# Routing and gate groups of a PEER layer: remainders on VectorE alone, fixed fill points, and gate groups from block 41 on

### What does this kernel compute?

```python
def peer(x, w_query, sub_keys_1, sub_keys_2, expert_u, expert_v):
    qh = (xt @ w_query).reshape(T, PEER_HEADS, PEER_KEY_DIM)
    s1 = jnp.einsum('thd,nd->thn', qh[..., :half], sub_keys_1)
    s2 = jnp.einsum('thd,nd->thn', qh[..., half:], sub_keys_2)
    v1, i1 = lax.top_k(s1, 16)          # 8 heads, 128 sub-keys each
    v2, i2 = lax.top_k(s2, 16)
    cand = v1[..., :, None] + v2[..., None, :]
    top_s, top_j = lax.top_k(cand, 16)  # 128 experts per token, of 16384
    gate = softmax(top_s)
    ...
        a = gelu(einsum('cd,ced->ce', xc, expert_u[ec]))
        return einsum('ce,ced->cd', gc * a, expert_v[ec])
```

### What was edited?

Three things change together. GpSimd makes no remainders any more; VectorE makes all of them. The list of step numbers goes; a remainder is made at fixed places of the routing: none in the sub-key searches of the first tile, 5 in its `route`, 2 in each of the eight sub-key searches of the second tile, 15 in its `route`. And `NROUTE`, `NTURN` and `N0` go from 29, 30 and 33 to 36, 37 and 41, with the 64 gate groups spread over blocks 41 to 123 instead of 33 to 123.

```diff
-N0 = 33
-NROUTE = 29
-NTURN = 30
-FILL_AT = (54, 55, 57, 66, 68, 68, 76, 79, 79, 86, 89, 89, 97, 99, 99, 106, 109, 109, 119, 120, 120, 123, 124,
-           124, 127, 128, 129, 130, 131,)
+N0 = 41
+NROUTE = 36
+NTURN = 37
-POOL_LOW = range(5, 26, 3)
-GROUP_AT = [N0 + g * (123 - N0) // 63 for g in range(GN)]
+GROUP_AT = [N0 + g * 21 // 16 for g in range(GN)]
...
-            for c in POOL_LOW:
-                pool.wait_ge(u_hi, c + 1)
-                nc.gpsimd.tensor_tensor(u_rest_of(c), u_raw(c), hi[:, c % UH, :].bitcast(F32), ALU.subtract
-                                        ).then_inc(u_lo_pool, 1)
             pool.wait_ge(table_ready, 1)
...
-                if c in POOL_LOW:
-                    pe.wait_ge(u_lo_pool, pool_lows(c))
-                else:
-                    pe.wait_ge(u_lo, c + 1 - pool_lows(c))
+                pe.wait_ge(u_lo, c + 1)
...
             def fill(n=1):
                 for _ in range(n):
                     c = filled[0]
-                    if c not in POOL_LOW:
-                        dve.wait_ge(u_hi, c + 1)
-                        v.tensor_tensor(u_rest_of(c), u_raw(c), hi[:, c % UH, :].bitcast(F32), ALU.subtract).then_inc(u_lo, 1)
+                    dve.wait_ge(u_hi, c + 1)
+                    v.tensor_tensor(u_rest_of(c), u_raw(c), hi[:, c % UH, :].bitcast(F32), ALU.subtract).then_inc(u_lo, 1)
                     filled[0] += 1
...
-            def top16(jobs):
+            def top16(jobs, fills):
                 for o in (0, 8):
                     for vals, _, s in jobs:
                         did(v.max(vals[:, o:o + 8], s))
-                    pace()
+                    if o and fills > 2:
+                        fill()
                     settle()
                     for vals, idx, s in jobs:
                         did(v.max_index(idx[:, o:o + 8], vals[:, o:o + 8], s))
-                    pace()
+                    if fills:
+                        fill()
                     if o == 0:
                         settle()
                         for vals, _, s in jobs:
                             did(v.match_replace(s, vals[:, 0:8], s, TAKEN))
-                        pace()
+                        if fills > 2:
+                            fill()
                     settle()
...
-                    pace()
-                settle()
-                top16([(tv[:, hh, :], ti[:, hh, :], cand[:, hh, :]) for hh in range(PH)])
+                if t:
+                    fill()
+                settle()
+                top16([(tv[:, hh, :], ti[:, hh, :], cand[:, hh, :]) for hh in range(PH)], 4 * t)
...
-                    pace()
+                    if t or part and h0:
+                        fill()
                     settle()
                     did(v.tensor_tensor(eqh, eqh, cande[:, h0:h1, 0:n].unsqueeze(2).to_broadcast([P, nh, HK, n]), ALU.mult))
-                    pace()
+                    if t or part and h0:
+                        fill()
                     settle()
                     did(v.tensor_reduce(tfp, eqh, AX_X, ALU.add))
-                    pace()
+                    fill()
...
-                pace()
+                if t:
+                    fill()
...
             for b in range(0, 2 * PH, 2):
-                subkey_tops(1, b)
+                subkey_tops(1, b, 2)
             route(1)
```

More of the change, by code:

```diff
@@ L332, in peer_layer_kernel @@
         u_hi, u_lo, v_hi, v_lo = sem("u_hi"), sem("u_lo"), sem("v_hi"), sem("v_lo")
-        u_lo_pool = sem("u_lo_pool")
         pe_h, gelu_done, pre_gated, gated = sem("pe_h"), sem("gelu_done"), sem("pre_gated"), sem("gated")
@@ L366, in u_rest_of @@
             return lo[:, b, :] if b < 4 else hi[:, 3, :]
-        def pool_lows(c):
-            return sum(b <= c for b in POOL_LOW)
         def v_slot(c):
@@ L1582, in top16, with subkey_tops @@
                             did(v.match_replace(s, vals[:, 0:8], s, TAKEN))
-                        pace()
+                        if fills > 2:
+                            fill()
                     settle()
-            def subkey_tops(t, b):
+            def subkey_tops(t, b, fills):
                 dve.wait_ge(sk_saved, 2 * PH * t + b + 2)
-                top16([(V[:, t, i, :], IX[:, t, i, :], sc[t][:, i, :]) for i in (b, b + 1)])
+                top16([(V[:, t, i, :], IX[:, t, i, :], sc[t][:, i, :]) for i in (b, b + 1)], fills)
             dve.wait_ge(trig, 2)
@@ L1663, in _ @@
             for b in range(0, 10, 2):
-                subkey_tops(0, b)
+                subkey_tops(0, b, 0)
             def route(t):
@@ L1769, in block_gate @@
                 v.tensor_tensor(a, gel[:, c % 2, 0:n], a, ALU.mult).then_inc(gated, 1)
-            assert filled[0] == NROUTE and steps[0] >= FILL_AT[-1]
+            assert filled[0] == NROUTE
             while filled[0] < N0 - 1:
```

### What did one profiled run look like?

The page is one execution under the profiler, slowest core; times in us unless marked ns, Lnnn a source line. Parts: engine busy times, 40 slices in busy tenths (PEclk is TensorE's granted clock), DMA queues, the critical chain, the costliest instruction groups (busy, mean ns, idle before and its releaser), DMA issues.

```text
span 990.3 us, 17661 instructions
## 1 busy us (share of the span) xinstructions
PE 974.4 (98%) x6306; PEld 870.2 (88%) x6306; DVE 761.6 (77%) x1879; ACT 531.3 (54%) x1121; POOL 312.0 (32%) x370
## 2 busy tenths in 40 slices
PE   9999999999999999999999999999999999999996
PEld 4888866999999999999999999988888888888885
DVE  4577635799898888889999999666666666666668
ACT  3555522234446888888888887433333333333341
POOL 1000000000220999999999998000000000000000
PEclk9999999999999999999999999999999999999998
DMA  9383202873555454454454454766555556555551
GB/s 328 140 349 129 107 2 77 264 298 109 189 177 171 166 171 160 161 164 163 164 170 155 167 166 155 252 237 192 192 190 195 193 192 200 191 199 190 192 171 42
DMA packets 48807, 176.52 MB, mean 178 GB/s; under 512 B 5185, under 2 KB 6225, under 8 KB 47569
## 3 DMA queue, kind: packets, MB, share of 16 engines
q1 hardware_dynamic: 48320, 173.82, 51.8%
q0 software_dynamic: 400, 1.58, 0.5%
HBM read 174.33 MB, written 1.05 MB: 177 GB/s over the span
## 4 chain that ended last, share of the span: by engine, by line
PE 88%; DVE 7%; DMA 2%; ACT 1%; issue 1%; SPq 1%; DVEq 0%
PE ps L488 86%; DMA arena<-in_w_tok 2%; DVE lo L1560 1%; PE ps L681 1%; DVE pair L1748 1%; DVE arena L1693 1%; DVE hi L1560 1%; DVE arena L1698 1%; DVE arena L1701 0%; ACT hi L1077 0%; SPq L386 0%; DVE slab L1758 0%; DVE arena L1762 0%; DVE xs L1837 0%; DVE xs L1831 0%
## 5 line engine op out<-in xcount | busy, mean ns | idle before, releaser
L488 PE MATMUL ps<-x1hl,hi 128*128 128x256 f32 x2248 | 374.2, 283 | 0.6 <-DVE hi L1560 0.6
L488 PEld LDWEIGHTS ps<-x1hl,hi 128*128 128x128 f32 x2248 | 330.4, 192 | 0.9 <-DVE hi L1560 0.8
L488 PE MATMUL ps<-hi,ahl 128*128 128x512 f32 x992 | 265.3, 389 | 0.0
L1248 ACT CAST hi<-slab 128x1024 fp32r<-128x1024 f32 x128 | 135.3, 1057 | 204.5 <-PE ps L488 204.5
L488 PE MATMUL ps<-x1hl,lo 128*128 128x256 f32 x824 | 233.2, 283 | 0.0
L488 PEld LDWEIGHTS ps<-hi,ahl 128*128 128x128 f32 x992 | 186.1, 188 | 38.6
L470 POOL TENSOR_SCALAR hot<-slab 128x128 fp32r<-128x128 f32 x224 | 197.6, 896 | 0.0
L488 PEld LDWEIGHTS ps<-x1hl,lo 128*128 128x128 f32 x824 | 158.2, 192 | 0.0
L1781 DVE TENSOR_TENSOR lo<-slab,hi 128x1024 fp32r<-128x1024 f32 x128 | 156.0, 1219 | 0.0
L488 PE MATMUL ps<-lo,ahl 128*128 128x512 f32 x496 | 152.6, 389 | 0.0
L1560 DVE TENSOR_TENSOR lo<-slab,hi 128x1024 fp32r<-128x1024 f32 x97 | 122.0, 1258 | 18.9 <-ACT hi L1077 18.5
(11 more groups left out here) (209 smaller groups left out, 1014.9 us busy)
## 6 DMA issues: line engine op xcount, KB each, us to landing
slab<-in_uT SPq DMA_DIRECT2D x128, 512.0 KB, 3.3
slab<-in_pv SPq DMA_DIRECT2D x128, 512.0 KB, 4.1
arena<-in_wq SPq DMA_DIRECT2D x32, 512.0 KB, 5.1
arena<-in_w_tok SPq DMA_DIRECT2D x8, 512.0 KB, 9.6
arena<-in_w_out SPq DMA_DIRECT2D x1, 4096.0 KB, 15.6
arena<-in_w_tok SPq DMA_DIRECT2D x1, 2048.0 KB, 15.6
arena<-in_w_tok SPq DMA_DIRECT2D x1, 1792.0 KB, 19.0
slab<-in_xT SPq DMA_DIRECT2D x4, 256.0 KB, 7.6
```

Source lines behind the costliest of these rows:

```text
L488: return nc.tensor.matmul(o, lhsT, rhs, start=start, stop=stop, skip_group_check=True)
L1248: nc.scalar.copy(hi[:, v_hi_slot(c), :], raw[:, v_slot(c), :]).then_inc(v_hi, 1)
```

### What were the times without the change?

| | before |
|---|---|
| time of the profiled execution | 992.11 us |
| its span in the profile | 990.3 us |
| TensorE matmul, busy | 974.4 us (98%) |
| VectorE, busy | 761.6 us (77%) |
| ScalarE, busy | 531.3 us (54%) |
| GpSimd, busy | 312.0 us (32%) |
| TensorE's share of the chain that ended last | 88% |
| longest wait of TensorE for another engine | 1.4 us |

### What was expected?

The prediction took TensorE to set the time, made to wait by GpSimd in the gate groups and VectorE in the routing: 992 + 18 (groups) + 4 (routing) = 1014 us, range 1003 to 1023.

### Did it help?

Slower: a run takes 0.73% more time than it did.

The changed kernel takes 998.97 us (998.42 to 1000.21) against 991.93 us for the kernel before in the same comparison: a ratio of 1.0073, interval 1.0059 to 1.0086, or 7.0 us (0.7%) slower. The forecast was 1014 us, range 1003 to 1023.

A forecast was written before the change was run, and what follows sets the result against it.

The forecast's parts named there:

- TensorE could only lose: Expert stage: TensorE is never idle and gets the same matmuls, so the change can only make it wait.
- GpSimd falls behind by 0.34 us a group: Gate groups: GpSimd's one-hots lag TensorE by 0.34 us per group, 22 us over 63 groups.
- GpSimd's 4.51 us: Gate groups: GpSimd's time for one group's one-hots, from two groups in a row taking 9.02 us.
- TensorE's 4.17 us: Gate groups: interval between groups over 82 blocks if TensorE is not held up; 4.53 us before.
- two buffers save 3.8 us of it: Gate groups: with two buffers GpSimd can be ahead by at most 3.8 us, leaving about 18 us of TensorE waiting.
- the kernel before lost nothing there: Gate groups before the change: GpSimd was just balanced, 4.51 us a group against one every 4.53 us.
- VectorE stays just below GpSimd: Gate groups: VectorE, with about 4.4 us of work per group, stays just below GpSimd.
- the remainders in the routing cost 4 us: Second routing pass: VectorE's work and 15 fills take 55 us against TensorE's 43 us; 4 us of waiting after buffering.
- the estimated 36 us: Second routing pass: VectorE's own work, 17 us one-hot searches, 12 us top-16 searches, 7 us small ones.
- 18 us were forecast for the groups: Gate groups: about 18 us of TensorE waiting remain after the buffers' lead, and nothing behind gives that back.

### Why was the prediction wrong?

The direction and the main cause were right, the size was not. The main cause, as measured: packing the 64 gate groups into 82 blocks instead of 90 leaves 4.23 us for a group, and GpSimd, which writes one-hots for it, needs 4.43 us; VectorE is just behind it. TensorE lost 9.2 us between the first and the last group instead of 2.7 us. With the groups alone moved in the kernel before, it took 1000.5 us against 992.0, the full loss; with one GpSimd write per pair of groups left out of the changed kernel, it took 993.2 us instead of 999.0.

- **That TensorE could only lose: right.** It was busy throughout, the change gives it the same matmuls, and what it waited more among the groups came out at the end (6.5 us of the 7.0).
- **That GpSimd falls behind by 0.34 us a group: mis-sized; it is 0.20 us.** This is the step that failed, and two small errors made it. GpSimd's 4.51 us was added up from the records of two neighbouring groups of the old kernel, which overlap a little (from start to end the two take 8.96 us, 4.48 us each), and it was carried over to the new kernel, where GpSimd needs 4.43 us. Its time for a group depends on the schedule: VectorE's remainders hold it up (with half their length it was busy 0.70 us less a group), and with 1.30 instead of 1.43 blocks in a group there are fewer of them. Over all 64 groups the old kernel's GpSimd took 4.55 us each (295.0 us, less 4.0 us of waiting). And TensorE's 4.17 us rested on "169 matmuls in 20 us", 0.118 us each; the count of a short stretch includes matmuls that began ahead of it, and over 270 us without a wait (2253 matmuls, in a run of the changed kernel with remainders of half the length) it is 0.120 us, or 4.23 us a group. The forecast was a small difference of two large numbers: errors of 2% and 1.5% in them turned 12.6 us over 63 groups into 22 us (0.34 x 63 is 21.4).
- **That two buffers save 3.8 us of it: about right.** 12.6 - 9.2 = 3.4 us. And with the groups alone moved in the old kernel, where GpSimd could start 21 us earlier than in the changed one, it waited 20.2 us for TensorE and the loss was the same 9.2 us: it got no further ahead.
- **That the kernel before lost nothing there: wrong.** It lost 2.7 us already, in gaps that the busy time of TensorE hid for the most part (from 330 to 610 us, 278.72 busy us in 280 us, but 2314 matmuls where the pace of 2253 in 270 us gives 2336). Of the 9.2 us of waiting only 6.5 are new.
- **That VectorE stays just below GpSimd: right in order, too mild in effect.** VectorE's work was 4.1 us a group (255.18 us busy in 270 us, at 4.38 us a group) and not 4.4, but that is still close to the 4.23 us there are. With that GpSimd write left out, the changed kernel still lost 3.3 us between the first and the last group, with waits for the one-hot operands that VectorE writes, and it stayed 2.2 us above the old kernel with the same write left out (991.0 us). No run made VectorE lighter alone, so that this rest is VectorE's is read from the waits.
- **That the remainders in the routing cost 4 us: wrong; they cost nothing.** The first expert matmul and the first gate group give TensorE's time for the blocks that run beside the routing (first starts, before and after; the first groups start at 325.76 and 350.94 us):

```profile
L488 PE MATMUL ps<-x1hl,hi x2248: 279/283/385, 229.0 to 632.5; 128*128 128x256 f32 x188
```

```profile
L477 PE MATMUL ps<-x1hl,hi x2248: 277/283/386, 231.0 to 641.2; 128*128 128x256 f32 x188
```

  That is 96.8 us for 798 matmuls before and 120.0 us for 990 after. The 192 more take 23.0 us at 0.120 us, so only 0.1 us of waiting was added. In the second routing pass VectorE kept up. The rows of 286 to 338 us in the changed kernel, its remainders (`lo` and `hi`) and the largest groups of its own work:

```profile
L1545 DVE TENSOR_TENSOR lo<-slab,hi 128x1024 fp32r<-128x1024 f32 x15 | 18.3, 1221 | 4.2 <-ACT hi L1063 4.1
L1675 DVE TENSOR_TENSOR arena<-arena,slab 128x1600 f32<-128x1600 f32 (+1 forms) x3 | 5.1, 1710 | 0.0
L1681 DVE TENSOR_TENSOR arena<-arena 128x1600 f32<-128x1600 f32 (+1 forms) x3 | 5.1, 1708 | 0.0
L1685 DVE TENSOR_REDUCE arena<-arena 128x32 f32<-128x1600 f32 (+1 forms) x3 | 5.1, 1701 | 0.0
L1545 DVE TENSOR_TENSOR hi<-slab,hi 128x1024 fp32r<-128x1024 f32 x3 | 3.7, 1219 | 0.0
L1556 DVE FIND_INDEX8 arena<-arena 128x8 uint32<-128x50 f32 x16 | 2.9, 207 | 0.0
```

  All groups of that stretch other than remainders add up to about 29 us, not the estimated 36 us: 15.3 us instead of 17 in the three one-hot searches, 8.3 us instead of 12 in the top-16 searches (over 50 columns, shorter than those over 128), the rest in small ones. VectorE even sat idle 4.1 us waiting for ScalarE's high parts. Moving the groups alone, with the old routing, lost no less than the full change (1000.5 against 999.0 us).

In sum: 18 us were forecast for the groups where 6.5 came, and 4 us for the routing where 0.1 came.

### What carries over to other kernels?

When an engine feeds a fixed number of small jobs to the busiest engine, compare its time for one job with the interval that the schedule leaves, over many jobs and from start to start: here 0.20 us in 4.4 decided. The time for one job is itself a result of the schedule: GpSimd's fell from 4.55 to 4.43 us as fewer of VectorE's remainders came to a group. To see how much a busy TensorE really loses, count its matmuls in a long stretch against one that has no waits; its busy share hides short gaps. The Trainium skill, in "Perfetto Trace Analysis" under "Identifying the Most-Contended Engine", calls the matmul busy share no good measure of how close TensorE is to its limit and names the weight loads' busy share in its place. The traces agree: from 350 to 620 us 8.0 us of matmuls were missing, while the matmuls' busy time was 4.1 us short and that of the weight loads 6.9 us. The page's reason, that pipelined matmuls look smaller in the trace, does not fit here: a record lasts 283 ns where the next matmul starts 120 ns later, and the busy share comes out too high.

### What was not expected of the hardware?

A GpSimd write of one one-hot takes 0.6 us when VectorE makes no remainder, and much longer while it makes some. Both are seen side by side at the start of the groups in the kernel after (GpSimd, its third row once more write by write, then VectorE; start, duration, count):

```profile
344.16 1.75 POOL L463 TENSOR_SCALAR hot<-slab 128x128 fp32r<-128x128 f32 x3
345.89 1.17 POOL L459 TENSOR_SCALAR pair<-slab 128x128 fp32r<-128x128 f32 x2
347.05 4.87 POOL L463 TENSOR_SCALAR hot<-slab 128x128 fp32r<-128x128 f32 x4
```

```profile
347.05 1.33 POOL L463 TENSOR_SCALAR hot<-slab 128x128 fp32r<-128x128 f32 x1
348.36 2.40 POOL L463 TENSOR_SCALAR hot<-slab 128x128 fp32r<-128x128 f32 x1
350.73 1.18 POOL L463 TENSOR_SCALAR hot<-slab 128x128 fp32r<-128x128 f32 x2
```

```profile
342.85 1.17 DVE L1733 TENSOR_SCALAR pair<-slab 128x128 fp32r<-128x128 f32 x4
346.65 3.70 DVE L1545 TENSOR_TENSOR lo<-slab,hi 128x1024 fp32r<-128x1024 f32 x3 [2.63 <-ACT hi L1063]
350.27 1.16 DVE L1733 TENSOR_SCALAR pair<-slab 128x128 fp32r<-128x128 f32 x4
```

From 344.02 us VectorE is idle, and three writes take 1.75 us. From 346.65 to 350.35 us it makes three remainders back to back, of some 1.23 us each. The first write that starts while they run takes 1.33 us and the second 2.40 us, until 0.4 us after the end of the last remainder; the two writes behind it, beside VectorE's pair writes, take 1.18 us together. Over the whole kernel after, the 194 writes whose records overlap no remainder took 0.60 us in the mean, the 158 others 1.09 us. With remainders of half the length the mean of all writes fell from 0.82 to 0.70 us. The Trainium skill, page "SBUF — State Buffer", section "SBUF: two separate sides", describes a port pair shared by the two engines, which a VectorE instruction with two SBUF inputs and a GpSimd instruction that reads SBUF take from each other for a whole instruction. The remainder (a subtraction of two SBUF tiles) and the one-hot write are such a pair, and the trace agrees: 1.09 against 0.60 us.
